# Spatial products of the first mixer behind each chunk of its transforms, weight splits between chunks, and the fourth modulation tile with the third chunk

### What is the reference?

```python
mod = (s_lat @ ada_w[layer] + ada_b[layer])[:, None, :]
mod_c = s_ctx @ ada_w[layer] + ada_b[layer]
h = modulate(x, norm1_g[layer], sh1, sc1)          # and the same of ctx with mod_c

def fourier_mix(f):
    return jnp.fft.fftn(f.astype(jnp.float32), axes=(1, 3), norm="ortho").real

def chunk_sgu(u, v, w_s, b_s):
    vc = rms_norm(v).reshape(B_, L // CHUNK, CHUNK, G, C)
    s = jnp.einsum('gpq,bnqgc->bnpgc', w_s, vc) + b_s.T[None, None, :, :, None]
    return u * s.reshape(B_, L, G, C)

def even_mixer(h, w_in, w_s, b_s, w_out):
    p = h @ w_in                                    # 1024 -> 3 * 512: f, u, v
    a = fourier_mix(f)
    b = chunk_sgu(gelu(u), gelu(v), w_s, b_s)
    return jnp.concatenate([a, b], axis=-1) @ w_out
```

### What was edited?

Modulation tile 1 goes from chunk 3 to chunk 2 of the first projection, its fold from the third to the first block of chunk 3, and two warm calls stand where there were three. In the mixer each spatial product `s` follows its chunk `a` on TensorE. On VectorE the split of weight tile 4 (`lo(4)`) leaves its place ahead of the copies of `B`; its four pieces stand in the loop over chunks, which now holds the spatial work and the low part of `a` together. ScalarE casts `a` and `u*s` of one chunk in turn. The fold of modulation tile 9 goes behind the first output block.

```diff
--- before.py
+++ after.py
@@ -517,17 +517,16 @@
                 mod_rows(3)
             if k == 2:
                 mod_fold(3)
-            if k == 3:
                 mod_rows(1)
             e.wait_ge(s_wlo, k // 2 + 1)
             e.wait_ge(s_hlo, hz0[0] + 2 * k + 2)
 
         def last_fold(k, i):
-            if (k, i) == (3, 2):
+            if (k, i) == (3, 0):
                 mod_fold(1)
 
         e.wait_ge(s_raw[0], landed[0])
-        abreast([("f", c) for c in range(4)], 512, [(wpair(0), c) for c in range(4)], first_rows, q=0, n=3,
+        abreast([("f", c) for c in range(4)], 512, [(wpair(0), c) for c in range(4)], first_rows, q=0, n=2,
                 inside=last_fold)
         wlast[0] = filled(("f", 3))
         mod_rows(4)
@@ -573,25 +572,25 @@
                     e.matmul(pt[:, L * s:L * s + L], B[:, 0:P], cl[:, n, :], start=n == 0, stop=False)
                     ins = e.matmul(pt[:, L * s:L * s + L], B[:, P:2 * P], sl[:, n, :], start=False, stop=n == 1)
             ins.then_inc(fullsem(("a", g)))
+            pt = take(e, ("s", g))
+            if g == 0:
+                e.wait_ge(s_vn, 4)
+            for n in range(4):
+                ins = e.matmul(pt[:, P * n:P * n + P], vN[:, n, P * g:P * g + P], wsT[:, g, :], start=True, stop=True)
+            ins.then_inc(fullsem(("s", g)))
             if g == 1:
                 mod_rows(8)
             if g == 2:
                 mod_fold(8)
         mod_rows(9)
-        e.wait_ge(s_vn, 4)
-        for g in range(4):
-            pt = take(e, ("s", g))
-            for n in range(4):
-                ins = e.matmul(pt[:, P * n:P * n + P], vN[:, n, P * g:P * g + P], wsT[:, g, :], start=True, stop=True)
-            ins.then_inc(fullsem(("s", g)))
-            if g == 0:
-                mod_fold(9)
         for i in range(2):
             e.wait_ge(s_wlo, cum[4 + i])
             for c in range(4):
                 rows(("eo", 4 * i + c), 512, 3 + i, c,
                      ready=(lambda k: e.wait_ge(*emptied(("a", k))) if k < 4 else e.wait_ge(s_alo, k - 3))
                      if i == c == 0 else None)
+                if i == c == 0:
+                    mod_fold(9)
             wlast[3 + i] = filled(("eo", 4 * i + 3))
         mod_rows(10)
         sum_tokens(1)
@@ -1258,7 +1257,6 @@
             if n == 2:
                 mod_copy(7)
         mod_add(7)
-        lo(4)
         for g in range(4):
             for n in range(0, 4, 2):
                 e.wait_ge(*filled(("B", g, n)))
@@ -1271,28 +1269,29 @@
                     e.wait_ge(*at)
                     e.tensor_tensor(vn[n], vn[n], sm[n][:, 4:8].unsqueeze(2).to_broadcast([P, 4, P]),
                                     MULT).then_inc(s_vn, 1)
-        for g in range(4):
-            e.wait_ge(s_ahi, g + 1)
-            e.tensor_tensor(hs_[1][:, g, :], bank(("a", g))[:, :], hs_[0][:, g, :].bitcast(F32),
-                            SUB).then_inc(freesem(("a", g)), 1)
-            if g == 2:
-                mod_add(8)
-        mod_copy(9)
         e.wait_ge(s_rows, 16)
         for g in range(4):
             bs = bc[:, P * g:P * g + P].unsqueeze(1).to_broadcast([P, 4, P])
             s = wk[g % 2][:, 0:512]
             e.wait_ge(*filled(("s", g)))
+            if g >= 2:
+                e.wait_ge(s_uout, g - 1)
             e.tensor_tensor(s.rearrange("p (n q) -> p n q", n=4), bank(("s", g))[:, :].rearrange("p (n q) -> p n q", n=4),
                             bs, ADD).then_inc(freesem(("s", g)), 1)
             e.wait_ge(*emptied(("s", g)))
             e.wait_ge(*emptied(("u", g)))
             e.tensor_tensor(uT[:, g, :], uT[:, g, :], s, MULT).then_inc(s_uout, 1)
-            if g == 0:
-                mod_add(9)
+            e.wait_ge(s_ahi, 2 * g + 1)
+            e.tensor_tensor(hs_[1][:, g, :], bank(("a", g))[:, :], hs_[0][:, g, :].bitcast(F32),
+                            SUB).then_inc(freesem(("a", g)), 1)
+            lo(4, g, g + 1)
+            if g == 2:
+                mod_add(8)
             e.wait_ge(s_uout, g + 1)
-            e.wait_ge(s_ahi, 4 + g + 1)
+            e.wait_ge(s_ahi, 2 * g + 2)
             e.tensor_tensor(hs_[1][:, 4 + g, :], uT[:, g, :], hs_[0][:, 4 + g, :].bitcast(F32), SUB).then_inc(s_alo, 1)
+        mod_copy(9)
+        mod_add(9)
         for i in range(2):
             if i:
                 lo(5)
@@ -1901,9 +1900,8 @@
         for g in range(4):
             e.wait_ge(*filled(("a", g)))
             e.copy(hs_[0][:, g, :], bank(("a", g))[:, :]).then_inc(s_ahi, 1)
-            if g == 1:
+            if g == 2:
                 mod_copy(8)
-        for g in range(4):
             e.wait_ge(s_uout, g + 1)
             e.copy(hs_[0][:, 4 + g, :], uT[:, g, :]).then_inc(s_ahi, 1)
         for i in range(2):
```

### What does the profiler show before the change?

The page is one execution under the profiler, slowest core; times in us unless marked ns, Lnnn a source line. Parts: engine busy times, 40 slices in busy tenths (PEclk is TensorE's granted clock), DMA queues, the critical chain, the costliest instruction groups (busy, mean ns, idle before and its releaser), DMA issues.

```text
span 2206.9 us, 27387 instructions
## 1 busy us (share of the span) xinstructions
PE 2081.7 (94%) x11616; PEld 1393.6 (63%) x11616; DVE 845.5 (38%) x1566; ACT 585.0 (27%) x1002; POOL 72.1 (3%) x119
## 2 busy tenths in 40 slices
PE   7999999999999899999998999989899989999997
PEld 4777888778878579999988843433334333444332
DVE  4345443353575667755465521111211111111112
ACT  4223332342342655544366210000000000000001
POOL 0000000000000330000041000000000000000000
PEclk9999999999999999999999999999999999999999
DMA  9543343333431564545433899999999999999996
GB/s 368 196 153 115 115 152 115 112 108 105 153 115 47 211 210 161 176 161 200 169 119 149 329 364 395 428 427 428 429 427 428 427 427 428 428 427 427 427 410 281
DMA packets 164819, 592.88 MB, mean 269 GB/s; under 512 B 9138, under 2 KB 83890, under 8 KB 139348
## 3 DMA queue, kind: packets, MB, share of 16 engines
q1 hardware_dynamic: 163028, 589.68, 67.8%
q10 hardware_dynamic: 1664, 1.39, 0.2%
HBM read 590.00 MB, written 1.05 MB: 268 GB/s over the span
## 4 chain that ended last, share of the span: by engine, by line
PE 77%; DMA 14%; DVE 4%; ACT 3%; issue 2%; SPq 0%; ACTq 0%; DVEq 0%
PE ps L1008 23%; PE ps L290 14%; PE ps L291 14%; PE ps L292 13%; DMA ring<-in_w_up_dram 10%; PE ps L957 3%; PE ps L976 2%; DMA ring<-in_ada_w_dram 2%; DVE wr L1142 2%; PE ps L436 2%; ACT big L2128 1%; DMA ring<-in_even_w_in_dram 1%; PE ps L451 1%; PE ps L1033 1%; ACT wr L1827 1%
## 5 line engine op out<-in xcount | busy, mean ns | idle before, releaser
L1008 PE MATMUL ps<-ring,big 128*64 128x512 f32 x3008 | 679.9, 604 | 61.1 <-DMA ring<-in_w_up_dram 41.4
L1008 PEld LDWEIGHTS ps<-ring,big 128*64 128x64 f32 x3008 | 244.6, 139 | 466.5 <-issue 459.5
L290 PE MATMUL ps<-h_hi,wr 128*128 128x512 f32 (+1 forms) x960 | 338.5, 353 | 4.2 <-DVE h_lo L1295 2.6
L1142 DVE TENSOR_TENSOR wr<-ring,wr 128x1024 fp32r<-128x1024 f32 (+1 forms) x248 | 286.3, 1211 | 137.8 <-ACT wr L1827 137.7
L291 PE MATMUL ps<-h_lo,wr 128*128 128x512 f32 (+1 forms) x960 | 331.7, 346 | 0.0
L292 PE MATMUL ps<-h_hi,wr 128*128 128x512 f32 (+1 forms) x960 | 331.4, 345 | 0.0
L1827 ACT CAST wr<-ring 128x1024 fp32r<-128x1024 f32 (+1 forms) x248 | 239.3, 1032 | 117.1 <-PE ps L292 93.1
L290 PEld LDWEIGHTS ps<-h_hi,wr 128*128 128x128 f32 x960 | 183.5, 191 | 37.2 <-issue 11.5
L291 PEld LDWEIGHTS ps<-h_lo,wr 128*128 128x128 f32 x960 | 183.3, 191 | 22.3 <-issue 1.7
L292 PEld LDWEIGHTS ps<-h_hi,wr 128*128 128x128 f32 x960 | 183.3, 191 | 21.7
L2128 ACT ACTIVATE big<-ps,s 128x128 f32<-128x128 f32 x64 | 24.0, 456 | 364.0 <-PE ps L957 364.0
(11 more groups left out here) (343 smaller groups left out, 2630.7 us busy)
## 6 DMA issues: line engine op xcount, KB each, us to landing
ring<-in_w_gate_dram SPq DMA_DIRECT2D x62, 2048.0 KB, 22.1
ring<-in_w_up_dram SPq DMA_DIRECT2D x59, 2048.0 KB, 18.3
ring<-in_w_down_dram SPq DMA_DIRECT2D x57, 2048.0 KB, 22.1
ring<-in_ada_w_dram SPq DMA_DIRECT2D x24, 2048.0 KB, 10.9
ring<-in_ffn_w_up_dram SPq DMA_DIRECT2D x44, 1024.0 KB, 7.6
ring<-in_ffn_w_down_dram SPq DMA_DIRECT2D x16, 1408.0 KB, 6.2
ring<-in_w_in_dram SPq DMA_DIRECT2D x9, 2048.0 KB, 8.0
ring<-in_odd_w_qkv_dram SPq DMA_DIRECT2D x6, 2048.0 KB, 7.8
```

The lines of the kernel that those rows point to most:

```text
L290: e.matmul(o, l[0], r[0], start=first, stop=False)
L1008: ins = e.matmul(pts[hf][HALF[z], :], lhs[:, k, HALF[z]], wt, start=k == 0, stop=False, skip_group_check=True)
L1142: e.tensor_tensor(wr[:, x], ring[:, x], h.bitcast(F32), SUB).then_inc(s_wlo, 1)
```

### How long did it take before?

| what | value |
|---|---|
| time, median of 3 runs | 2204.83 us (2202.77 to 2205.24) |
| the profiled execution | 2208.53 us, its span 2206.9 us |
| TensorE matmul busy | 2081.7 us, 94% of the span |
| VectorE, ScalarE busy | 845.5 us, 585.0 us |
| chain that ended last | PE 77%, DMA 14%, DVE 4%, ACT 3% |
| granted TensorE clock, whole span | 0.983 |
| granted clock from 28 to 34 us, from 149 to 161 us | 0.73, 0.86 |
| DMA from 28 to 50 us | 387 GB/s |
| three warm matmul calls ahead of the first projection (L451) | 27.71 to 31.1 us |
| one chunk `a` (16 L573/L574 matmuls) | 3.5 us |
| 512-column matmul of the projections, from start to start, at full clock | 0.23 us |

### What did the forecast say?

The prediction took TensorE, busy 94% of the span, as the bound, so its idle and half-clock time counts. Mixer 6.4 us plus first projection 2.0 us made 8.4 us, so 2196.4 us, range 2193.0 to 2201.0.

### Faster or slower?

| kernel | median, us | lowest to highest |
|---|---|---|
| before (7 runs) | 2206.53 | 2202.77 to 2209.73 |
| changed (7 runs) | 2199.64 | 2196.73 to 2202.51 |

A forecast was written before the change was run, and what follows sets the result against it.

The forecast's parts named there:

- the two waits at the transforms: Mixer: TensorE's 1.35 and 0.76 us waits vanish once VectorE's weight split no longer delays the copies of B; 2.1 us.
- the waits of 0.77 and 1.81 us in the first output block: Output projection: waits for the last low parts of u*s vanish as VectorE's chunk work fits under TensorE's; 2.6 us.
- the moved fold: Mixer: the fold moved behind the first output block costs the same in either place.
- 1.7 us of half clock: Output projection: nine matmuls after the second wait, 0.42 us each against 0.23 at full clock, regain full clock; 1.7 us.
- the first projection gains 2.0 us: First projection: earlier modulation tile 1 and one warm call less together gain 2.0 us.
- One warm call less: First projection: the chunk starts about 1.1 us earlier, of which some goes back to the half clock.
- The wait of 1.22 us for the fifth chunk: First projection: the wait goes with modulation tile 1 a chunk earlier, products near 39.5, load landed about 38.5 (estimate).
- the prediction's own counter-case: Tile 1 late, TensorE idle about 3 us, half clock; mixer handoffs bring old waits back: 2208 us; chance of slower 0.04.
- the rest follows TensorE: Rest of the kernel: it follows TensorE, expert loads too, as TensorE releases their slots; nothing lost behind.
- 6.4 foretold: Mixer: 2.1 us of first waits, 2.6 of output-block waits and 1.7 of clock, together 6.4 us.
- the 8.4 foretold: Whole kernel: 6.4 us from the mixer and 2.0 from the first projection; chance of faster 0.85.

### Why the prediction came out as it did

The main cause of the 7.5 us is the mixer: with the edits in the mixer alone the kernel took 2202.22 us, where the kernel before took 2208.76 in the same session, and the ratio makes it 6.0 us less (3.5 to 8.2). The stretch from the fold of modulation tile 7 to the seventh matmul of the second output block takes 38.5 us in its trace, against 45.4 in the first trace of the kernel before.

- **That the two waits at the transforms go with the weight split, 2.1 us.** Right. They stood at 1.35 and 0.76 us because VectorE split a weight tile for 4.6 us while products waited to be copied. With the split alone put back in one piece the stretch grew by 2.0 us in the trace and the wait of 1.35 us returned; of the other, 0.15 us came back. The timed runs (2203.10 us, ratio 0.9971 against 0.9966 of the whole change) do not resolve a share of this size.
- **That the waits of 0.77 and 1.81 us in the first output block go, because VectorE's 4.0 us for a chunk fit under TensorE's 4.6.** Right. In the changed kernel VectorE needs 3.8 us for a chunk and TensorE 4.34, and the output block has no wait. With the spatial products back behind all transforms, everything else of the mixer in its old order too, and only the split left in pieces, waits of 0.58 and 1.81 us returned and the stretch grew by 2.9 us.
- **That the moved fold costs the same in either place.** Right, from start to start 0.89 us before (145.76 to 146.65) and 0.82 after (150.06 to 150.88).
- **That 1.7 us of half clock go with the last wait.** Right of the two traces compared, too sure as a rule of this kernel. Behind the wait of 1.81 us the granted clock fell to half, from 2.4 to 1.2 GHz, in three traces (both of the kernel before, and the one with the projection's edits alone) and stayed at 1.00 in the fourth, that with the products put back. From the wait to the seventh matmul of the second block the first trace took 3.75 us and the fourth 2.17, so the fall cost 1.6 us. With the waits of the kernel before filled by idle matmuls one trace had no fall, but the time was 2207.93 against 2207.49 us. So whether the wait brings the fall was not shown, and its price in an average execution, which lies below 1.7 us, was not settled. The Trainium skill, in "TensorE: Matmul & The Clock Gate", Part 1, "What's actually happening", says of the start of a kernel that the same kernel shows 6, 11 or 14 slow matmuls from run to run. The traces here show such a spread in the middle of a kernel: the kernel before has nine slow matmuls behind this wait in one trace and seven in the next.
- **That the first projection gains 2.0 us.** This is the term that was mis-sized. In four traces with the old order the fifth chunk starts at 49.81, 48.16, 49.44 and 49.28 us, in four with the new at 48.02, 47.80, 48.59 and 48.56: 0.9 us between the means. Timed alone, the projection's edits are worth 0.7 us, with an interval that holds zero (ratio 0.9988 to 1.0006). Both halves of the term were too large.
  - *One warm call less, 1.1 us less some half clock.* The calls ran at half clock in the first trace of the kernel before (3.89 us for three) and at full clock in the second (2.20 us). The split of the first weight tile on VectorE, which the prediction does not name, then sets the start: with two calls TensorE waited 0.47, 1.03 and 0.78 us for it in three of four traces. The projection starts at 30.35 us in the mean of the four old traces and at 29.86 in the new, 0.5 us apart.
  - *The wait of 1.22 us for the fifth chunk.* It did go in all four traces. But the estimate had modulation tile 1 landed at 38.5 us and asked for at 39.5. In no trace did its products start before 39.42; in the changed kernel they waited 0.26 us for the load, and with the projection's edits alone TensorE was there at 38.6 and waited 0.83 us. (With the split of weight tile 4 put back, TensorE waited 1.70 us for the load of an earlier modulation tile, at 34.61.) That the tile lands late was the prediction's own counter-case; it came true on this small scale, and not with the 3 us and the fall of the clock.
- **That the rest follows TensorE and nothing is lost.** Right. From behind the next norm to the last matmul all eight traces take between 1986.2 and 1990.1 us, the changed kernel 1988.2 and the two of the kernel before 1987.0 and 1989.0.

So 6.85 us by the trace of the mixer (6.4 foretold) and about 0.9 of the projection (2.0 foretold) come to 7.75; timed one by one the two parts gave 6.0 and 0.7, and together 7.5 (5.3 to 9.9). That the 8.4 foretold was so near is in part luck: one term was a little small and the other twice too large. Most of the mixer's 0.45 us comes from pricing a wait by its idle time. From start to start the waits of 1.35 and 0.76 us cost 1.5 and 1.0 us (from the fold of tile 7 to the first chunk 9.32 against 7.81 us, from chunk to chunk 4.45 against the 3.45 of an undisturbed one), and the stretch from 154.46 to 160.99 us, twelve matmuls of 0.23 us, lost 3.8 us and not 3.5. The new wait of 0.36 us for ScalarE's copy took part of that back.

### What carries over to other kernels?

Where two engines work behind a third, look for the order in which the second engine's chain for a piece fits under the third's time for it; here 3.8 under 4.3 us made the waits in the output block go with no work removed. Where a step that needs a load is moved earlier, compare the new time with the landing: here two traces had to wait for it until 39.4 and 39.6 us, and what is saved ahead of that moment does not come through. Where a filler ahead of a step is taken out, look for what else that step waits for. Before a half-clock stretch is counted as gain, look at a second execution of the same kernel.

### What did the runs show of the hardware?

The granted clock fell also where TensorE had not waited. In the first trace of the kernel before the mean from 197 to 211 us was 0.76, that is near 7 us at half (0.50 from 201.9 to 208.6), after 40 us with no wait, projection matmuls at first and at the end some of one or two columns. The changed kernel had 1.00 over the same work, and so had the second trace of the kernel before. What decides it was not found. The same view of both, 14 us of the norm in each, first the kernel before:

```profile
197.00:211.00 14.00, 14.00 (x69) 9.88 (x69) 7.97 (x24) 5.01 (x11) 0.00 (x0) 0.76 0.87 300
```

```profile
188.30:202.30 14.00, 13.24 (x79) 9.41 (x78) 9.06 (x26) 5.92 (x13) 0.00 (x0) 1.00 0.87 300
```

And it can fall when work has resumed: in the kernel with the projection's edits alone TensorE had resumed at 155.27, behind the wait of 1.81 us, and ran three matmuls at the full rate before it halved at 156.07 (0.42 us from start to start, then).

```profile
155.61 0.40 PE L291 MATMUL ps<-h_lo,wr 128*128 128x512 f32 x1
155.85 0.42 PE L292 MATMUL ps<-h_hi,wr 128*128 128x512 f32 x1
156.07 0.62 PE L290 MATMUL ps<-h_hi,wr 128*128 128x512 f32 x1
156.49 0.63 PE L291 MATMUL ps<-h_lo,wr 128*128 128x512 f32 x1
```
